# The triangular inverse of a gated delta rule kept as 128x64 per head

**Profile.** The page is one execution under the profiler, slowest core; times in us unless marked ns, Lnnn a source line. Parts: engine busy times, 40 slices in busy tenths (PEclk is TensorE's granted clock), DMA queues, the critical chain, the costliest instruction groups (busy, mean ns, idle before and its releaser), DMA issues.

```text
span 1776.4 us, 18424 instructions
## 1 busy us (share of the span) xinstructions
PE 1541.7 (87%) x5974; PEld 940.2 (53%) x5974; DVE 954.2 (54%) x2207; ACT 533.4 (30%) x1470; POOL 584.2 (33%) x596
## 2 busy tenths in 40 slices
PE   7999888886878676556559999999999999999997
PEld 2645464443444222122114867777774678677774
DVE  1786677767686877788773464311223355321212
ACT  2234334442433343323221443211111353211111
POOL 1000047777777777777750012100000002100000
PEclk9999999999989899777779999999999999999999
DMA  9874059999999999999996320744441521364410
GB/s 366 323 265 174 19 210 407 409 409 409 409 406 409 396 409 409 386 404 403 403 405 239 129 95 1 272 154 155 143 165 37 190 95 48 130 227 152 142 48 24
DMA packets 170725, 438.50 MB, mean 247 GB/s; under 512 B 12531, under 2 KB 59027, under 8 KB 170500
## 3 DMA queue, kind: packets, MB, share of 16 engines
q0 software_dynamic: 81824, 299.86, 43.1%
q1 hardware_dynamic: 88806, 137.46, 22.1%
HBM read 436.23 MB, written 1.05 MB: 246 GB/s over the span
## 4 chain that ended last, share of the span: by engine, by line
PE 56%; DMA 14%; DVE 10%; POOL 9%; issue 6%; DVEq 2%; ACT 2%; SPq 1%; ACTq 0%; POOLq 0%
PE psum L1190 16%; DMA arena<-in_expert_u,indices 13%; PE psum L1201 6%; POOL arena L1337 5%; PE psum L964 5%; POOL arena L1332 4%; DVE arena L2291 2%; PE psum L872 2%; PE psum L1215 2%; PE psum L1178 2%; PE psum L848 2%; PE psum L990 2%; PE psum L555 2%; PE psum L1144 1%; DVEq L2223 1%
## 5 line engine op out<-in xcount | busy, mean ns | idle before, releaser
L834 PE MATMUL psum<-arena 128*128 128x512 f32 x382 | 236.5, 704 | 195.3 <-ACT arena L1621 191.5
L2291 DVE CUSTOM_DVE_ANT_0 arena<-arena,psum 128x1024 f32<-128x1024 f32 x224 | 273.5, 1221 | 127.0 <-DMA arena<-in_expert_u,indices 110.1
L1332 POOL DMA_INDIRECT arena<-in_expert_u,indices x256 | 255.4, 998 | 87.1 <-issue 62.2
L1190 PE MATMUL psum<-activations_T,weight_ring 128*128 128x256 f32 x1280 | 279.2, 379 | 0.0
L1337 POOL DMA_INDIRECT arena<-in_expert_v,indices x256 | 251.3, 982 | 81.1 <-issue 71.3
L1190 PEld LDWEIGHTS psum<-activations_T,weight_ring 128*128 128x128 f32 x1280 | 243.0, 190 | 39.8 <-issue 7.7
L2533 DVE SCALAR_TENSOR_TENSOR arena<-psum,small,arena 128x254 f32<-128x254 f32 (+1 forms) x176 | 76.7, 477 | 321.2 <-ACT arena L1792 317.6
L834 PEld LDWEIGHTS psum<-arena 128*128 128x128 f32 x382 | 68.0, 209 | 337.2 <-ACT arena L1621 308.2
L835 PE MATMUL psum<-arena 128*128 128x512 f32 x382 | 221.9, 666 | 0.0
L1286 POOL TENSOR_TENSOR small<-small 128x1 f32<-128x1 f32 (+5 forms) x30 | 30.7, 1024 | 532.8 <-DVE small L2427 194.4
L1609 ACT ACTIVATE activations_T<-activations_T 128x1 f32<-128x1 f32 x256 | 51.8, 202 | 392.7 <-DVE activations_T L2291 392.6
(11 more groups left out here) (408 smaller groups left out, 2033.2 us busy)
## 6 DMA issues: line engine op xcount, KB each, us to landing
weight_ring<-in_ffn_w_in SPq DMA_DIRECT2D x44, 1024.0 KB, 7.7
weight_ring<-in_w_in SPq DMA_DIRECT2D x14, 2048.0 KB, 9.5
arena<-in_ffn_w_out POOLq DMA_DIRECT2D x22, 1024.0 KB, 5.3
weight_ring<-in_w_ada SPq DMA_DIRECT2D x8, 2048.0 KB, 11.2
weight_ring<-in_w_out SPq DMA_DIRECT2D x6, 2048.0 KB, 8.1
weight_ring<-in_w_ada SPq DMA_DIRECT2D x16, 512.0 KB, 10.1
weight_ring<-in_w_pq SPq DMA_DIRECT2D x4, 2048.0 KB, 15.9
weight_ring<-in_w_in SPq DMA_DIRECT2D x2, 2080.0 KB, 17.0
```

The costliest lines, as they stand in the source:

```text
L834: mm(o0, DIAG[:, j % ND, :], VROWS[n % NV][:, 0:512], start=m == 0, stop=last)
L1190: ins = mm(o[:, wh * SEQ:(wh + 1) * SEQ], w[:, k, wh * 256 + g * P:wh * 256 + (g + 1) * P], XTP[:, k, :], start=k == 0, stop=k == KT - 1)
L1332: nc.gpsimd.indirect_dma_start(UROWS[g % NU], None, a["expert_u"], bass.IndirectOffsetOnAxis(ap=where, axis=0)).then_inc(sem(f"u_row{g % N ...
L2291: ttr(out=DOTJ[n >= UNIT], in0=UROWS[n % NU], in1=h2, scale=1.0, scalar=0.0, op0=ALU.mult, op1=ALU.add, accum_out=DOT[:, i, m:m + 1]).then ...
```

**Timings so far.**

| | us |
|---|---|
| median of three runs | 1778.91 (1774.71 to 1780.10) |
| the profiled execution's own time | 1778.22 |
| its span | 1776.4 |
| TensorE matmul (PE) busy | 1541.7 (87%) |
| TensorE weight load (PEld) busy | 940.2 (53%) |
| VectorE (DVE) busy | 954.2 (54%) |
| ScalarE (ACT) busy | 533.4 (30%) |
| GpSimd (POOL) busy | 584.2 (33%) |
| first layer's inverse, PE busy within 1060 to 1088 | 26.83 of 28.00 |
| second layer's inverse, PE busy within 1481 to 1509 | 27.01 of 28.00 |

**Task.**

```python
def gated_delta_rule(q, k, v, beta, g):
    ...
    decay = jnp.exp(jnp.where(tril, g[..., :, None] - g[..., None, :], -jnp.inf))
    kb = k * beta[..., None]
    A = jnp.where(strict, jnp.einsum('bhnik,bhnjk->bhnij', kb, k) * decay, 0.0)
    eye = jnp.eye(C, dtype=A.dtype)
    T = lax.linalg.triangular_solve(A + eye, jnp.broadcast_to(eye, A.shape), left_side=True,
                                    lower=True, unit_diagonal=True)
    u = jnp.einsum('bhnij,bhnjv->bhniv', T, v * beta[..., None])
    w = jnp.einsum('bhnij,bhnjk->bhnik', T, kb * jnp.exp(g)[..., None])
    ...
```

**Change tried.** The inverse TI is kept as 128x64 per head: rows 0 to 63 hold the upper diagonal block, rows 64 to 127 the lower one, in the same 64 columns. TW shrinks likewise, so "below" and the update have 64 moving columns. The weights of both (AM and TU) stay 128x128. The turn is no longer a transpose of 128x128 but, per head, two float32 matmuls with TI (128x64) as the weights and 64 columns of the identity moving, one into output partitions 0 to 63 and one into 64 to 127 (two column groups). The first turn, of AM, becomes a matmul with a folded identity EYE. ScalarE copies the upper blocks of TU, and VectorE copies the lower ones; TensorE waits for that copy through a new semaphore `tu_below` before each update from level 2 on. VectorE's subtractions and ScalarE's copies handle 256 columns or fewer where they had 512, and TI is no longer filled with the identity.

```diff
--- before.py
+++ after.py
@@ -261,9 +261,10 @@
         C0 = BASE + 12288
         QKR = v(C0, 2, 2, 512)
         RTMP = v(C0 + 2048, 2, 512)
-        TI = v(C0, 8, P)
+        TI = v(C0, 8, 64)
+        EYE = v(C0 + 512, 64)
         TU = v(C0 + 1024, 8, P)
-        TW = v(C0 + 2048, 8, P)
+        TW = v(C0 + 2048, 8, 64)
         QKT2 = v(C0 + 3072, 2, 4, SEQ)
         MO1 = v(0, 2, D, of=XT)
         AM = v(C0 + 3072, 2, 8, P)
@@ -1044,10 +1045,10 @@
                     pe.wait_ge(sem("am_first"), 2 * L + half + 1)
                     o = bank_d()
                     for h in range(DH):
-                        ins = turn(o[:, h * P:(h + 1) * P], AM[:, 0, half * 4 + h, :], ident)
+                        ins = mm(o[:, h * 64:(h + 1) * 64], AM[:, 0, half * 4 + h, :], EYE, start=True, stop=True)
                     ins.then_inc(d_full, 1)
                     t_done[half] = c["d"]
-                m["level"] = [c["d"]]
+                m["level"], m["inverse_turned"] = [c["d"]], []
                 by_keys(DQF)
 
                 def below(lv, half):
@@ -1061,9 +1062,9 @@
                     for h in range(DH):
                         n = half * 4 + h
                         if lv == 6:
-                            ins = mm(o[64:P, h * 64:(h + 1) * 64], AT[0:64, half, h, 64:P], TI[0:64, n, 0:64], start=True, stop=True)
+                            ins = mm(o[64:P, h * 64:(h + 1) * 64], AT[0:64, half, h, 64:P], TI[0:64, n, :], start=True, stop=True)
                             continue
-                        ins = mm(o[:, h * P:(h + 1) * P], AM[:, lv % 2, n, :], TI[:, n, :], start=True, stop=True)
+                        ins = mm(o[:, h * 64:(h + 1) * 64], AM[:, lv % 2, n, :], TI[:, n, :], start=True, stop=True)
                     ins.then_inc(a_full, 1)
                     tw[half] = c["a"]
 
@@ -1072,10 +1073,12 @@
                 for lv in range(1, 6):
                     for half in range(2):
                         pe.wait_ge(a_free, tw[half])
+                        if lv > 1:
+                            pe.wait_ge(sem("tu_below"), 10 * L + 2 * (lv - 2) + half + 1)
                         o = bank_d()
                         for h in range(DH):
                             n = half * 4 + h
-                            ins = mm(o[:, h * P:(h + 1) * P], TU[:, n, :], TW[:, n, :], start=True, stop=True)
+                            ins = mm(o[:, h * 64:(h + 1) * 64], TU[:, n, :], TW[:, n, :], start=True, stop=True)
                         ins.then_inc(d_full, 1)
                         t_done[half] = c["d"]
                     m["level"].append(c["d"])
@@ -1083,15 +1086,18 @@
                         pe.wait_ge(d_free, t_done[half])
                         o = bank_a()
                         for h in range(DH):
-                            ins = turn(o[:, h * P:(h + 1) * P], TI[:, half * 4 + h, :], ident)
+                            for side in (slice(0, 64), slice(64, P)):
+                                ins = mm(o[side, h * 64:(h + 1) * 64], TI[:, half * 4 + h, :], ident[:, side], start=True, stop=True)
                         ins.then_inc(a_full, 1)
+                        m["inverse_turned"].append(c["a"])
                         below(lv + 1, half)
                 for half in range(2):
                     pe.wait_ge(a_free, tw[half])
+                    pe.wait_ge(sem("tu_below"), 10 * L + 8 + half + 1)
                     o = bank_d()
                     for h in range(DH):
                         n = half * 4 + h
-                        ins = mm(o[0:64, h * 64:(h + 1) * 64], TW[64:P, n, 0:64], TU[64:P, n, 64:P], start=True, stop=True)
+                        ins = mm(o[0:64, h * 64:(h + 1) * 64], TW[64:P, n, :], TU[64:P, n, 64:P], start=True, stop=True)
                     ins.then_inc(d_full, 1)
 
                 pe.wait_ge(d_free, c["d"])
@@ -1725,21 +1731,22 @@
                     o = full()
                     act.copy(BROWS[:, i, :, :], o.rearrange("p (h j) -> p h j", h=4)).then_inc(a_free, 1)
                 af(Z2[:, :, :], Z2[:, :, :], ACT.Silu).then_inc(sem("z_silu"), 1)
-                def heads_of(T, half):
+
+                def heads_of(T, half, cut):
 
                     o = full()
-                    act.copy(T[:, 4 * half:4 * half + 4, :], o.rearrange("p (h j) -> p h j", h=4)).then_inc(a_free, 1)
+                    act.copy(T[cut, 4 * half:4 * half + 4, 0:64], o[cut, 0:256].rearrange("p (h j) -> p h j", h=4)).then_inc(a_free, 1)
 
                 for half in range(2):
-                    heads_of(TW, half)
+                    heads_of(TW, half, slice(0, P))
                 for lv in range(1, 6):
                     for half in range(2):
-                        heads_of(TU, half)
+                        heads_of(TU, half, slice(0, 64))
                         if lv < 5:
-                            heads_of(TW, half)
+                            heads_of(TW, half, slice(0, P))
                         else:
                             o = full()
-                            act.copy(TW[64:P, 4 * half:4 * half + 4, 0:64], o[64:P, 0:256].rearrange("p (h j) -> p h j", h=4)).then_inc(a_free, 1)
+                            act.copy(TW[64:P, 4 * half:4 * half + 4, :], o[64:P, 0:256].rearrange("p (h j) -> p h j", h=4)).then_inc(a_free, 1)
                 for i in range(2):
                     o = full()
                     squares([(v(C0 + 3072 + (4 * i + h) * P, P), o[:, h * P:(h + 1) * P], i * 4 + h) for h in range(DH)])
@@ -2397,8 +2404,8 @@
                     if g == 4:
                         o = full()
                         copy(GC[:, :, :], o[:, 0:8].rearrange("p (i h) -> p i h", i=2)).then_inc(d_free, 1)
-                        for T in (TI, TU):
-                            ins = copy(T[:, :, :], bcast(ident, 1, [P, 8, P]))
+                        tt(EYE, ident[:, 0:64], ident[:, 64:P], ALU.add)
+                        ins = copy(TU[:, :, :], bcast(ident, 1, [P, 8, P]))
                         ins.then_inc(sem("t_init"), 1)
                 share = iter([(b, 0) for b in range(2)])
 
@@ -2467,11 +2474,11 @@
                         if lv == 0:
                             o = full()
                             tt(TU[:, s, :], TU[:, s, :], AM[:, 0, s, :], ALU.subtract)
-                            tt(TI[:, s, :], TI[:, s, :], o.rearrange("p (h j) -> p h j", h=4), ALU.subtract).then_inc(d_free, 1)
+                            tt(TI[:, s, :], bcast(EYE, 1, [P, DH, 64]), o[:, 0:256].rearrange("p (h j) -> p h j", h=4), ALU.subtract).then_inc(d_free, 1)
                             continue
                         o = full()
                         if lv < 6:
-                            tt(TI[:, s, :], TI[:, s, :], o.rearrange("p (h j) -> p h j", h=4), ALU.subtract).then_inc(d_free, 1)
+                            tt(TI[:, s, :], TI[:, s, :], o[:, 0:256].rearrange("p (h j) -> p h j", h=4), ALU.subtract).then_inc(d_free, 1)
                         else:
                             corner = TU[0:64, s, 64:P]
                             tt(corner, corner, o[0:64, 0:256].rearrange("p (h j) -> p h j", h=4), ALU.subtract).then_inc(d_free, 1)
@@ -2482,6 +2489,10 @@
                         tt(AT[:, 2, :, :], AT[:, 2, :, :], DEC[:, :, 2, :], ALU.mult)
                         dve.drain().then_inc(sem("qkd_ready"), 1)
                     if 0 < lv < 6:
+                        for half in range(2):
+                            n = m["inverse_turned"][2 * (lv - 1) + half]
+                            dve.wait_ge(a_full, n)
+                            copy(TU[64:P, 4 * half:4 * half + 4, 64:P], PS[64:P, 4 + (n - 1) % 4, 0:256].rearrange("p (h j) -> p h j", h=4)).then_inc(sem("tu_below"), 1)
                         dve.drain()
                 pairs = [slice(g * 2 * P, (g + 1) * 2 * P) for g in range(2)]
                 for e in pairs:
```

**Effect.** The edit hardly moved the run time (+0.25%).

The changed kernel takes 1783.25 us (median of 22 runs, 1779.35 to 1785.54) against 1778.55 us (1774.71 to 1781.24) for the kernel before in runs beside it. The ratio is 1.0025, with a 95% interval of 1.0018 to 1.0031: 3.2 to 5.5 us slower. It lies inside the forecast range (1774.5 to 1789), and the kernel is slower by 4.7 us, more than twice the forecast 2 us and clear of the noise within which the forecast had put it.

The account below looks back on a forecast made before the run. TensorE was taken to bound the inverse, at the rate of its weight loads. Turns +1, gain product +2, head and tail -1 sum to +2 us: 1781 us, range 1774.5 to 1789.

Parts of the forecast that it names:

- The step that products would not get faster: TensorE's "below" and update: weight loads set the rate, so halving the moving columns gives nearly nothing.
- The step that two column groups load side by side: TensorE's turns: loads of two column groups overlap, so a turn's 16 records take about 0.6 us, not about 1.1.
- The strongest rival: Turns' two column groups load one after the other: 0.45 us more each, 9 us, 1790 us; slower overall 0.29.
- The step on the cost of a turn: TensorE's 20 turns: no change from 0.60 us, at most 0.05 us more per turn, 1 us in all.
- The step on the gain product: VectorE's 2.65 us product waits for half 1's copy, ends about 1.2 us later: +0.9 us per layer, about +2 us.
- Head and tail of the stage: Shorter VectorE subtractions at the inverse's start, shorter ScalarE copy at its end: -0.5 us per layer, -1 us together.

**Why the prediction held in direction and missed in its terms.**

The change halved the moving columns of the products of a triangular inverse but left their weights 128 columns wide, and made each turn of the inverse from 4 transposes into 16 matmul records in two column groups. The kernel got 0.25% slower (interval 0.18% to 0.31%), 4.7 us between the medians. The forecast was +2 us, within the noise.

**Main cause.** TensorE sets the pace of the stage, and its pace there is that of the weight loads. The halved moving columns gave nothing: with only those halved in the kernel before, the time was 1.000 of it (0.999 to 1.001), and eight records still took 0.89 us. The turns cost more: 0.62 us where they had cost 0.39 and 0.44, and another 0.14 us ahead of the second one of each level. A level went from 4.55 to 5.09 us; from the first turn to the first product with the finished inverse a layer went from 22.30 to 24.49 us, less 0.47 us won ahead of it, or 3.4 us over two layers. The rest of the 4.7 us is within the interval (3.2 to 5.5 us) and is not accounted for.

**The step that products would not get faster: right.** It rested on loads with only four moving columns at 115 ns each, and the kernel before with only the moving columns halved shows it. What did speed the products up was splitting each 128-wide weight load into two of 64 in two column groups: 16 records in 0.47 us instead of 8 in 0.89, and 1767.65 us, 0.9938 of the kernel before. That is as many weight columns in all; the gain is that the two groups load side by side. Eight 64-wide loads into one quadrant of the array take 0.54 us in the kernel before, so sixteen of them one after the other would take about 1.1 us (an estimate). The Trainium skill, "TensorE: Matmul & The Clock Gate", section "LDWEIGHTS (loading the stationary operand)", gives a load as its columns over 1.2 in ns. An estimate by that page for 128 columns is 107 ns; eight records in 0.89 us are 111 ns each, so the trace agrees.

**The step that two column groups load side by side: right, on a row that did not show it.** Sixteen 64-wide records added 0.46 us when each turn was made twice. The strongest rival, loads one after the other, would have had 0.9 us there and 9 us in all. The prediction took the overlap from 16 records with 256 moving columns in four column groups, done in 1.07 us. Their matmuls overlap, but their loads are only 32 columns wide:

```profile
973.62 0.59 PEld L928 LDWEIGHTS psum<-activations_T,weight_ring 128*32 128x32 f32 x16 [0.76 <-issue]
```

One after the other, at a quarter of 111 ns each, they would take 0.44 us (an estimate), so this row could not tell the two cases apart.

**The step on the cost of a turn: mis-sized.** The prediction allowed 0.05 us per turn, 1 us in all. It had compared the records themselves (0.60 us before, about 0.6 us after), and left out what lies between groups. Between transposes and products, all 128 wide, the next load starts under the last matmul, so a turn of 0.60 us costs 0.44. Between 128-wide weights and column groups it does not: going out of a turn costs 0.16 us over its 0.46 us of records, and going in costs 0.14 us. A level has two of the first and one of the second that shows, 0.46 us, and the bodies add 0.09 us: 0.55 us, against 0.54 measured. The other way in, ahead of the first turn of a level, is hidden: there the turn had waited for VectorE's subtraction, and what the shorter subtraction freed (0.69 to 0.42 us) went into the switch, so this step stayed at 1.93 us. The trace of the kernel before had this price: in the last level its transposes and the quadrant matmuls behind them are 0.59 and 0.58 us apart from load to load (1503.94 to 1504.53, 1505.14 to 1505.72), where 0.39 and 0.44 us are usual. Putting both turns of a level side by side, which removes one pair of switches, took the level from 5.09 to 4.91 us with the same records. The Trainium skill, "TensorEngine Tiling (Array Packing)", section "Key Properties", states: "Changing tiling mode (not just tile) drains the TensorE". The 0.14 and 0.16 us agree with that, and where turns and products had the same width they were gone.

**The step on the gain product: wrong.** The prediction let VectorE's product of 2.65 us start later, behind its new second copy, and put 2 us on the path for it. It did start behind the copy, but took 1.23 us, and the subtraction behind it was on time: the level was 5.09 us long like the others. Before, the product had started at 1491.34 while a mask product of GpSimd ran from 1490.53 to 1492.90; after, the mask had ended at 1496.12 and the product began at 1496.58. With both turns side by side it started at 1491.30, 0.60 us before the mask's end, and took 1.68 us:

```profile
1489.55 2.35 POOL L1366 TENSOR_TENSOR arena<-arena 128x1024 f32<-128x1024 f32 x1 [2.55 <-PE psum L1081]
...
1491.30 1.68 DVE L2473 TENSOR_TENSOR arena<-arena,activations_T 128x1024 f32<-128x1024 f32 x1 [0.16 <-issue]
```

In both cases it ended 1.08 or 1.09 us after the mask did, however early it began. So of its 2.65 us about 1.4 us were waiting. The Trainium skill, "SBUF — State Buffer", section "Who interferes with whom", says that a `tensor_tensor` with both inputs in SBUF contends with GpSimd's reads; the traces agree. No run here moved that product alone.

**Head and tail of the stage: right in sum.** The prediction gave them -0.5 us per layer. Up to the first turn, where the subtractions are shorter, the trace shows -0.47 us; behind the last whole level, where it had counted on a shorter copy by ScalarE, nothing was won (4.10 us from there to the first product before, 4.15 us after).

So the prediction's sum, +1 us for the turns, +2 us for the gain product and -1 us for head and tail, measured about +4.4, 0 and -0.9 us: 0.54 us in each of the four whole levels of a layer, 4.3 us over two layers, and next to nothing in the last level, where the kernel before went to quadrants and paid for such switches too. The two errors partly cancelled: that the time came within 2.3 us of the forecast 1781 us is luck, and the slowdown that was forecast came from another place than the forecast had put it. The copies by two engines cost nothing that the trace shows: TensorE waits for none of them in the changed kernel.

**What to carry to other kernels.**

Ask of each small matmul whether its weight load or its moving data sets the pace; only that one is worth shortening, and here it was the load: splitting each 128-wide load into two column groups that load side by side made the stage 5.5 us per layer faster than in the kernel before, while 64 moving columns instead of 128 made it no faster. Keep neighbouring matmuls in one division of the array (all 128 wide, or all in the same column groups), or put those of each kind next to each other, as each change between the divisions used here costs about 0.15 us that the records' own durations don't show. And before moving an instruction in a sum, see whether its duration contains a wait for another engine: compare it with one of the same shape elsewhere.

**What the runs showed of the hardware that was not expected.**

- Going between 128-wide weights and two column groups costs 0.14 us one way and 0.16 us the other (steps of 1.03 against 0.89 us, and of 0.62 against the 0.46 us that 16 more records add).
- Weight loads of 64 columns in two column groups run at 29 ns each (16 in 0.46 us), loads of 128 columns at 111 ns (8 in 0.89 us): twice as many records, in half the time, for the same product.
- A product of 128x1024 on VectorE with both inputs in SBUF took 1.23 us when no GpSimd product ran. Begun within one, it took 2.65, 1.68 or 1.46 us, with 1.56, 0.60 or 0.38 us of the GpSimd product left, and each time ended 1.08 or 1.09 us after it. It goes the other way too: a GpSimd product begun 0.38 us before VectorE's ended took 2.60 instead of 2.36 us:

```profile
1482.88 2.37 POOL L1367 TENSOR_TENSOR arena<-arena 128x1024 f32<-128x1024 f32 x1 [1.70 <-PE psum L1083]
...
1485.95 2.60 POOL L1367 TENSOR_TENSOR arena<-arena 128x1024 f32<-128x1024 f32 x1 [0.71 <-PE psum L1083]
```

These last lines are from the timeline of the kernel with everything in column groups, where VectorE's product ran from 1484.87 to 1486.33.
